# Sample transposes between full units of head 5, a last tile in three pieces, and another order of x tiles and gate units

**Profiler page.** How to read it: one execution, slowest core, us unless ns; L and a number is a source line. 1 busy time by engine, 2 the same in 40 slices (tenths; PEclk the granted TensorE clock), 3 DMA queues, 4 the chain that set the end, 5 groups by cost and what they waited for, 6 DMA issues and landing times.

```text
span 525.0 us, 9168 instructions; the slowest of 8 cores (522.0 to 525.0 us)
## 1 busy us (share of the span) xinstructions
PE 509.3 (97%) x3319; PEld 288.2 (55%) x3319; DVE 299.2 (57%) x631; ACT 175.2 (33%) x254; POOL 90.9 (17%) x121
## 2 busy tenths in 40 slices
PE   7999999999999999999999999998999999999994
PEld 3688545666767767655544455544454444444441
DVE  1545462224585698867588788775575333434533
ACT  2678642111111111144243754554541011111111
POOL 1013121017044180031122200020100000001000
PEclk9999999999999999999999999998999999999999
DMA  7996958908345281450012569987221634434532
GB/s 223 331 344 199 211 114 132 174 7 134 55 82 82 32 138 26 82 82 12 1 51 39 87 107 177 120 125 117 41 45 37 213 145 143 141 131 161 188 138 81
DMA packets 49679, 62.32 MB, mean 119 GB/s; under 512 B 35995, under 2 KB 36363, under 8 KB 49091
## 3 DMA queue, kind: packets, MB, share of 16 engines
q1 hardware_dynamic: 43715, 45.19, 31.5%
q0 software_dynamic: 5632, 16.25, 20.5%
q10 hardware_dynamic: 288, 0.29, 0.2%
HBM read 60.16 MB, written 11.13 MB: 136 GB/s over the span
## 4 chain that ended last, share of the span: by engine, by line
PE 86%; DVE 5%; issue 3%; ACT 3%; DMA 1%; POOL 1%; DVEq 0%; POOLq 0%; SPq 0%; ACTq 0%
PE pp L364 29%; PE pp L409 21%; PE pp L519 20%; PE pp L448 8%; PE pp L422 4%; DMA s_xf<-x 1%; DVE s_smv L909 1%; PE pp L348 1%; PE pp L473 1%; ACT s_sl L702 1%; DVE s_sml L922 1%; ACT s_xT L609 1%; POOL s_sml L1210 1%; ACT s_junk L599 0%; PE pp L402 0%
## 5 line engine op out<-in xcount | busy, mean ns | idle before, releaser
L364 PE MATMUL pp<-s_xT,s_ring 128*128 128x512 bf16 (+2 forms) x1088 | 176.5, 319 | 4.6 <-DVE s_ug L961 1.9
L364 PEld LDWEIGHTS pp<-s_xT,s_ring 128*128 128x128 bf16 x1088 | 93.0, 98 | 83.3 <-issue 8.0
L409 PE MATMUL pp<-s_ring,s_xT 128*128 128x512 bf16 x384 | 85.0, 379 | 0.0
L409 PEld LDWEIGHTS pp<-s_ring,s_xT 128*128 128x128 bf16 x384 | 54.6, 145 | 25.7
L519 PE MATMUL pp<-s_WO,s_mixA 128*128 128x512 bf16 x256 | 60.5, 379 | 0.0
L519 PE MATMUL pp<-s_WO,s_mixB 128*128 128x512 bf16 x256 | 60.5, 379 | 0.0
L635 ACT ACTIVATE s_th<-pp 128x512 f32<-128x512 f32 x32 | 19.2, 598 | 110.6 <-PE pp L409 110.6
L865 DVE SCALAR_TENSOR_TENSOR s_X<-s_th,pp 128x256 bf16<-128x256 f32 x64 | 24.0, 415 | 51.6 <-ACT s_th L635 51.4
L725 ACT ACTIVATE s_yjunk<-s_yb 128x1024 bf16<-128x1024 f32 (+1 forms) x16 | 16.9, 1056 | 89.7 <-DVE s_yb L1044 89.7
L519 PEld LDWEIGHTS pp<-s_WO,s_mixB 128*128 128x128 bf16 x256 | 25.1, 98 | 30.2
L519 PEld LDWEIGHTS pp<-s_WO,s_mixA 128*128 128x128 bf16 x256 | 24.9, 98 | 30.0 <-issue 0.2
(11 more groups left out here) (124 smaller groups left out, 504.4 us busy)
## 6 DMA issues: line engine op xcount, KB each, us to landing
s_xf<-x SPq DMA_DIRECT2D x16, 512.0 KB, 15.1
s_ring<-w_in POOLq DMA_DIRECT2D x16, 512.0 KB, 8.0
s_yb<-x SPq DMA_DIRECT2D x16, 512.0 KB, 4.0
y<-s_yb SPq DMA_DIRECT2D x15, 512.0 KB, 2.9
s_wst<-w_in SPq DMA_DIRECT2D x4, 1024.0 KB, 15.9
s_WO<-w_out POOLq DMA_DIRECT2D x8, 512.0 KB, 8.5
s_vW<-w_in POOLq DMA_DIRECT2D x4, 512.0 KB, 10.7
s_st<-st SPq DMA_DIRECT2D x4, 480.0 KB, 10.6
```

Source lines behind the costliest of these rows:

```text
L364: ins = pe.matmul(out=bk[:, j * 512:j * 512 + n], lhsT=ring[:, s, k, j * 128:(j + 1) * 128], rhs=xT[:, k, col:col + n], start=(k == 0), st ...
L409: ins = pe.matmul(out=bk[:, j * 512:(j + 1) * 512], lhsT=xT[:, k, 2 * u + j:SEQ:PH], rhs=w, start=(k == 0), stop=(k == 7))
```

**Timings so far.**

| | before |
|---|---|
| time, median of 3 runs (lowest to highest) | 527.0 us (525.58 to 527.14) |
| profiled execution, its own time | 526.59 us |
| its span, slowest core (all cores) | 525.0 us (522.0 to 525.0) |
| granted TensorE clock, by core 0 to 7 | 0.994, 0.994, 0.995, 0.997, 0.994, 0.997, 0.997, 0.997 |
| TensorE busy | 509.3 us, 97% |
| VectorE, ScalarE, GpSimd busy | 299.2, 175.2, 90.9 us |
| the chain that ended last: TensorE, VectorE, issue, ScalarE | 86%, 5%, 3%, 3% |

**Reference program.**

```python
def _layer(x, conv_buf, chunk_len, norm_g, w_in, conv_w, conv_b, a_ln_g, a_ln_b,
           b_ln_g, b_ln_b, w_s, b_s, w_out):
    h = _rmsnorm(x, norm_g)
    z = h @ w_in                       # 1024 -> 6144
    a_val, a_gl, a_gate, b_u, b_v, b_gate = jnp.split(z, ...)
    a_in = a_val * jax.nn.sigmoid(a_gl)
    a_seq = jnp.concatenate([conv_buf, a_in], axis=1)
    a_conv = _depthwise_conv_valid(a_seq, conv_w, conv_b)          # width 31
    a_out = jax.nn.silu(_layernorm(a_conv, a_ln_g, a_ln_b)) * jax.nn.silu(a_gate)
    vn = _layernorm(b_v, b_ln_g, b_ln_b)
    gated = _spatial_gate(vn in chunks of 128 and 8 heads, w_s, b_s)
    b_out = b_u * gated * jax.nn.silu(b_gate)
    y = x + jnp.concatenate([a_out, b_out], axis=-1) @ w_out       # 2048 -> 1024
    return y, a_seq[:, -30:], b_v[:, -chunk_len:]
# a final RMSNorm follows; the layer is run on the prompts and on one new position of each sample
```

**Change tried.** Three things. In head 5 the samples' transposes are issued after the first full unit and no longer after head 4's unit of 16 samples; the two VectorE instructions that read them, the SiLU and the product follow later too, and slf moves to another place in SBUF. The last row tile is computed as 512, 256 and 256 columns, the last 256 in a PSUM tile of their own; each piece is added, squared and multiplied by the final gain as it comes, and the last scaling is a plain multiplication, one half on VectorE and one on ScalarE. In the first stage x tiles 4 and 5 are loaded ahead of weight slot 2, the gate units are reordered, 4 of 7 warm matmuls around the third transposes go, and the scaling of tiles 8 to 15 has the next tile's scale issued ahead of the present tile's product. Declarations of semaphores and of small tiles are left out below.

```diff
@@ -59,7 +59,7 @@
-G_ORDER = [(0, 0), (1, 0), (0, 1), (1, 1), (2, 0), (2, 1), (3, 0), (3, 1), (0, 2), (1, 2), (2, 2), (3, 2), (0, 3), (1, 3),
+G_ORDER = [(0, 0), (1, 0), (0, 1), (1, 1), (2, 0), (0, 2), (1, 2), (2, 1), (2, 2), (3, 0), (3, 1), (3, 2), (0, 3), (1, 3),
            (2, 3), (3, 3), (0, 4), (1, 4), (2, 4), (3, 4), (0, 5), (1, 5), (0, 6), (1, 6), (2, 5), (3, 5), (2, 6), (3, 6)]
@@ -177,7 +177,7 @@
         cbB = at("cbB", r5 + 26720, [128, D], F32)
-        slf = at("slf", r5 + 24768, [128, 8, NS], F32)
+        slf = at("slf", r5 + 28896, [128, 8, NS], F32)
         yt2 = at("yt2", r5 + 28896, [128, 2, 8, 128], BF16)
@@ -201,6 +201,7 @@
         fgB = at("fgB", r_xt + 16384, [128, D], F32)
+        ylz = at("ylz", r_xt + 27648, [128, D], F32)
         yjunk = at("yjunk", r_xt + 20480, [128, D], BF16)
@@ -518,9 +521,19 @@
                                         rhs=WO[:, k, half * 512:(half + 1) * 512], start=(k == 0), stop=(k == 15))
-                    if n == 16 and half == 0:
-                        ins.then_inc(pe_oh, 1)
                 ins.then_inc(pe_o, 1)
+
+            def out_proj_last():
+
+                bk = pairs.take(pe, ("o", 15), dve_ya, 17)
+                bk2 = pairs.take(pe, ("o", "last"), dve_ya, 17)
+                pe.wait_ge(dve_mb, 39)
+                for c, n, out in ((0, 512, bk[:, 0:512]), (512, 256, bk[:, 512:768]), (768, 256, bk2[:, 0:256])):
+                    for k in range(16):
+                        m = mixA if k < 8 else mixB
+                        ins = pe.matmul(out=out, lhsT=m[:, k % 8, 1920:2048], rhs=WO[:, k, c:c + n],
+                                        start=(k == 0), stop=(k == 15))
+                    ins.then_inc(pe_oh if c < 768 else pe_o, 1)
@@ -532,22 +545,22 @@
             gate(1, 1)
+            x_transposes(2)
+            pe.wait_ge(act_sg, 2)
+            warm(3)
             gate(2, 0)
-            gate(2, 1)
-            pe.wait_ge(act_sg, 5)
-            warm(4, 2)
-            x_transposes(2)
-            warm(3, 2)
-            gate(3, 0)
-            gate(3, 1)
             gate(0, 2)
             gate(1, 2)
+            gate(2, 1)
+            gate(2, 2)
+            gate(3, 0)
             x_transposes(3)
-            gate(2, 2)
+            gate(3, 1)
             gate(3, 2)
-            for s in range(3):
-                gate(s, 3)
+            gate(0, 3)
+            gate(1, 3)
             x_transposes(4)
+            gate(2, 3)
             gate(3, 3)
@@ -579,15 +592,16 @@
                     head_in(h, b)
+                    if b == 0 and h == 5:
+                        y_transposes_sample()
                     if b == 0 and h == 0:
...
                 head_in(h, 4)
-                if h == 4:
-                    y_transposes_sample()
-            for n in range(17):
+            for n in range(16):
                 out_proj(n)
+            out_proj_last()
@@ -712,10 +726,19 @@
                 act.activation(out=yjunk[:, 0:512], in_=yb[:, 0, 0:512], func=AF.Square,
-                               accum_out=ylast[:]).then_inc(act_yh, 1)
+                               accum_out=ylast[:, 0:1]).then_inc(act_yh, 1)
+                act.wait_ge(dve_yh, 3)
+                act.activation(out=yjunk[:, 512:768], in_=yb[:, 0, 512:768], func=AF.Square,
+                               accum_out=ylast[:, 1:2]).then_inc(act_yh, 1)
                 act.wait_ge(dve_ya, 17)
-                act.activation(out=yjunk[:, 512:1024], in_=yb[:, 0, 512:1024], func=AF.Square,
+                act.activation(out=yjunk[:, 768:1024], in_=yb[:, 0, 768:1024], func=AF.Square,
                                accum_out=yss[:, 16:17]).then_inc(act_ys, 1)
+
+            def y_apply_last():
+
+                act.wait_ge(dve_yz, 1)
+                act.wait_ge(pool_y, 17)
+                act.activation(out=ylz[:, 512:1024], in_=ylz[:, 512:1024], func=AF.Copy, scale=yr[:, 16:17]).then_inc(act_yf, 1)
@@ -735,33 +758,33 @@
             x_out(1)
+            mean_square(4)
+            mean_square(5)
             gate(1, 0)
             gate(0, 1)
-            mean_square(4)
             gate(1, 1)
-            mean_square(5)
+            x_out(2)
             gate(2, 0)
+            gate(0, 2)
+            mean_square(6)
+            gate(1, 2)
+            mean_square(7)
             gate(2, 1)
-            x_out(2)
-            mean_square(6)
+            mean_square(8)
+            gate(2, 2)
+            mean_square(9)
             gate(3, 0)
-            mean_square(7)
+            mean_square(10)
+            x_out(3)
             gate(3, 1)
-            gate(0, 2)
-            mean_square(8)
-            gate(1, 2)
-            x_out(3)
-            mean_square(9)
-            gate(2, 2)
-            mean_square(10)
+            mean_square(11)
             gate(3, 2)
-            mean_square(11)
+            mean_square(12)
             gate(0, 3)
-            mean_square(12)
+            mean_square(13)
             gate(1, 3)
-            mean_square(13)
+            x_out(4)
             gate(2, 3)
-            x_out(4)
             mean_square(14)
@@ -801,7 +824,7 @@
                         ln_silu(2 * CHUNKS[h, b] + 1)
-                    if h == 5 and b == 2:
+                    if h == 6 and b == 0:
                         ln_silu_sample()
@@ -810,8 +833,9 @@
             y_square_last()
-            act.wait_ge(dve_yf, 18)
-            act.dma_start(out=y_d[1920:2048, 512:1024], in_=yb[:, 0, 512:1024]).then_inc(d_yo[0], 16)
+            y_apply_last()
+            act.wait_ge(act_yf, 1)
+            act.dma_start(out=y_d[1920:2048, 512:1024], in_=ylz[:, 512:1024]).then_inc(d_yo[0], 16)
@@ -1024,6 +1048,15 @@
+            def sample_affine():
+                dve.wait_ge(pe_yts, 1)
+                bk = bf16_of(pairs.of["yts"])
+                dve.tensor_tensor(out=slf[:], in0=bk[:, 0:128].rearrange("p (c s) -> p c s", s=NS),
+                                  in1=alg.unsqueeze(2).broadcast_to([128, 8, NS]), op=ALU.mult).then_inc(dve_slf, 1)
+                dve.wait_ge(dve_slf, 1)
+                dve.tensor_tensor(out=slf[:], in0=slf[:], in1=alb.unsqueeze(2).broadcast_to([128, 8, NS]),
+                                  op=ALU.add).then_inc(dve_slf, 1)
+
             def mix_a(c):
@@ -1055,20 +1088,33 @@
                                   op=ALU.add).then_inc(dve_yh, 1)
+                dve.wait_ge(dve_yh, 1)
+                dve.tensor_tensor(out=ylz[:, 0:512], in0=yb[:, 0, 0:512], in1=fgB[:, 0:512], op=ALU.mult)
                 dve.wait_ge(act_yh, 1)
-                dve.tensor_scalar(out=yhalf[:], in0=ylast[:], scalar1=1.0 / D, scalar2=EPS, op0=ALU.mult,
+                dve.tensor_scalar(out=yhalf, in0=ylast[:, 0:1], scalar1=1.0 / D, scalar2=EPS, op0=ALU.mult,
                                   op1=ALU.add).then_inc(dve_yh, 1)
+                dve.wait_ge(pe_oh, 2)
+                dve.tensor_tensor(out=yb[:, 0, 512:768], in0=bk[:, 512:768], in1=yb[:, 0, 512:768],
+                                  op=ALU.add).then_inc(dve_yh, 1)
+                dve.wait_ge(dve_yh, 3)
+                dve.tensor_tensor(out=ylz[:, 512:768], in0=yb[:, 0, 512:768], in1=fgB[:, 512:768], op=ALU.mult)
                 dve.wait_ge(pe_o, 17)
-                dve.tensor_tensor(out=yb[:, 0, 512:1024], in0=bk[:, 512:1024], in1=yb[:, 0, 512:1024],
+                dve.tensor_tensor(out=yb[:, 0, 768:1024], in0=pairs.of["o", "last"][:, 0:256], in1=yb[:, 0, 768:1024],
                                   op=ALU.add).then_inc(dve_ya, 1)
+                dve.wait_ge(act_yh, 2)
+                dve.scalar_tensor_tensor(out=yhalf, in0=ylast[:, 1:2], scalar=1.0 / D, in1=yhalf, op0=ALU.mult,
+                                         op1=ALU.add).then_inc(dve_yh, 1)
+                dve.wait_ge(dve_ya, 17)
+                dve.tensor_tensor(out=ylz[:, 768:1024], in0=yb[:, 0, 768:1024], in1=fgB[:, 768:1024],
+                                  op=ALU.mult).then_inc(dve_yz, 1)
                 dve.wait_ge(act_ys, 17)
-                dve.wait_ge(dve_yh, 2)
-                dve.scalar_tensor_tensor(out=yms[:, 16:17], in0=yss[:, 16:17], scalar=1.0 / D, in1=yhalf[:], op0=ALU.mult,
+                dve.wait_ge(dve_yh, 4)
+                dve.scalar_tensor_tensor(out=yms[:, 16:17], in0=yss[:, 16:17], scalar=1.0 / D, in1=yhalf, op0=ALU.mult,
                                          op1=ALU.add).then_inc(dve_ym, 1)
                 dve.wait_ge(pool_y, 17)
-                for c in (0, 512):
-                    dve.scalar_tensor_tensor(out=yb[:, 0, c:c + 512], in0=yb[:, 0, c:c + 512], scalar=yr[:, 16:17],
-                                             in1=fgB[:, c:c + 512], op0=ALU.mult, op1=ALU.mult).then_inc(dve_yf, 1)
+                dve.wait_ge(dve_yz, 1)
+                dve.tensor_scalar(out=ylz[:, 0:512], in0=ylz[:, 0:512], scalar1=yr[:, 16:17], scalar2=None,
+                                  op0=ALU.mult).then_inc(dve_yf, 1)
@@ -1094,12 +1140,12 @@
             x_out(1)
```

(33 more changed lines are left out.)

**Predicted.** The prediction took TensorE, busy 97% of the span, as the bound. Head 5 (about 3.6 us), first stage (1.5) and end (0.3) sum to 5.4 us: 527.0 less 5.4 is 521.6 us, range 519.4 to 524.4.

**After the run.** Change in run time: -0.88%.

The kernel took 522.04 us (median of 4 runs, 521.73 to 522.79) against 526.93 us (525.58 to 527.14) for the kernel before: the ratio is 0.9912, 95% interval 0.9900 to 0.9924, so 4.9 us less.

The account below looks back on a forecast made before the run.

Parts of the forecast that it names:

- a wait and the clock after it at head 5's start: Head 5's first unit: TensorE's 1.9 us wait goes, and 1.7 us more where the clock fell; about 3.6 us saved.
- the other cores gain less: Head 5: cores at a mean clock of 0.997 should gain less, but they end earlier now.
- The transposes' tile at its new place: Head 5: the transposes' tile falls due three units later, about when VectorE has read it.
- the strongest way to a slower kernel: Slot 2 late, same wait at head 5's fourth unit, no gain at end: about 529 us; slower by over 0.3%: 0.05.
- a late weight slot 2: First stage, slower case: TensorE idles before slot 2's unit as long as in head 5 now, losing clock too (3.6 us).
- The first stage: Four warm matmuls (1.03 us) go, a 1.02 us wait closes, slot 2 may give 0.5 us back: 1.5 us saved.
- a closed wait of 1.02 us: First stage: the wait for ScalarE's copy of the fifth transposes should close, since two units, not one, now follow them.
- the late weight slot 2: First stage: slot 2 lands about 3.5 us later, just as its unit wants it, which may give 0.5 us back.
- The end: Last tile: last addition ends some 0.6 us later, scalings of 1.42 us become two side by side of about 0.6; 0.3 us saved.

**Why the prediction was right.**

**The main cause, as forecast: a wait and the clock after it at head 5's start.** The four PSUM tiles go round in turn. By taking one, the samples' transposes moved head 5's first unit on to the tile of head 4's fourth unit, which VectorE had still to read, behind two SiLUs of 4.2 us on ScalarE. With the transposes moved behind head 5's first full unit, and nothing else of the change, the kernel took 523.70 us against 527.34, ratio 0.9933 (0.9919 to 0.9948): 3.6 us of a measured total of 4.9. The forecast for this step was 3.6 us, of which 1.9 was the wait and 1.7 the clock. The wait was 1.82 to 1.94 us on all 8 cores of the kernel before; the loss of clock struck four of them (32 matmuls in 8.75 us, not 7.07) and those four had the longest spans, 523.5 to 525.0 us. That the other cores gain less, but set no bound, since they ended earlier, held too: from before to after the whole change the spans of those four fell by some 4.9 us on the mean and those of the other four by 3.6, and all of them now end between 518.4 and 520.2 us.

That the tile's turn and not the transposes' own time was the cost is shown by leaving them in place and moving only the SiLUs, with VectorE's products behind them, one unit earlier: the wait fell from about 1.9 to 0.7 us, no core lost clock at head 5, and the kernel took 524.72 us, ratio 0.9953.

**The transposes' tile at its new place.** The forecast was that it falls due about when VectorE has read it. VectorE was done at 365.59 us, the unit that takes the tile was due at about 365.86, and TensorE's matmuls did not wait, though the unit's weight loads did, until 365.71. The same wait three units later, one half of what the forecast named as the strongest way to a slower kernel (the other was a late weight slot 2), did not come, but by some 0.1 us only: "about when" could not tell on which side it would fall, and that part is luck. The stake was small, since waits of 0.7 to 0.8 us cost no clock here.

**The first stage.** Forecast: 1.5 us less, from four warm matmuls and a closed wait of 1.02 us, less half a microsecond for the late weight slot 2. Measured: the samples' convolution, the next landmark, starts 1.32 us earlier on the slowest core, and with this part alone 1.41 us earlier; that kernel took 525.20 us against 527.34, ratio 0.9959 (0.9942 to 0.9977). On the mean of all cores of the six profiled executions the landmark is 1.7 us earlier with the new first stage. The sum was right, one of its terms was not: nothing was lost to slot 2, whose cast waited for no load on any core of the kernel after. Instead the start of the second gate unit varies with the landing of the loads ahead of it, by 1.6 us over the cores of the kernel before and by 2.5 us over those after; between the two slowest cores it differs by 0.8 us, which was not forecast and is no effect of the change.

**The end.** Forecast: 0.3 us saved. The arithmetic up to the last issue came out so: the last addition ends 1.35 us after the last matmul where it was 0.79, thus 0.6 us later as forecast, and the last store is issued 0.36 us earlier. But the span ends 1.0 to 1.2 us behind the landing of that store, on every core of the six profiled executions, and for this landing the forecast had no term: it comes 2.6 us after the issue where it took 2.1. The first of the two stores is issued 3.74 us after the last matmul where it was 3.60, and in both kernels the second lands 2.74 us after that; so the span ended 7.59 us after the last matmul where it had been 7.36. With the last tile's part alone the kernel took 527.56 us against 527.34, ratio 1.0002 (0.9993 to 1.0012): nothing was gained.

The forecast was a gain of 5.4 us, to 521.6 us, and 4.9 us were measured, 522.04 us; the 0.3 us of the end, which did not come, are most of the difference. The three parts timed alone multiply to 0.9894, which with their intervals of 0.1 to 0.2% each agrees with the 0.9912 of the whole.

**What to carry to other kernels.**

Where PSUM tiles are handed out in turn, a small piece of work that takes a whole tile shifts every later unit's turn; ask which reader the next unit then waits for, and put the small piece where that reader is early. Price a wait of TensorE with the clock that may go with it: here 1.9 us of waiting cost the slowest core 3.6. Price the end of a kernel to the landing of the last store, not to its issue: the last of two stores was issued 0.36 us earlier and still landed later, for the first was issued 0.14 us later, and the pair had landed 2.74 us after the first issue either way.

**What the runs showed of the hardware.**

The same wait did not cost every core the same. Over the three profiled executions that keep the wait (the kernel before, the first-stage part alone, the last tile's part alone) it lasted 1.82 to 1.94 us in all 24 records of a core, and 9 of them then had a granted clock below 1.00, others in each execution: cores 0, 1, 2 and 4, then 3, 6 and 7, then 4 and 5. Waits of 1.82 us are found on both sides. After a wait of 0.71 to 0.82 us (the SiLUs one unit earlier) there was none in 8, and without a wait (the transposes moved, alone or with the rest) none in 16. The granted clock is a mean of two levels, full (2.4 GHz) and half (1.2 GHz): a matmul of 512 columns takes 0.216 us at the one, and after the wait on core 4 of the kernel before, the weight loads, one for each, come 0.43 us apart. Each fall made the next 32 matmuls 1.5 to 1.7 us longer. The mean clock of a whole span does not tell such a fall by itself: in the kernel after it is 0.995 to 0.997 though no core lost clock at head 5, because it takes in the time behind the last matmul, where for instance core 0's clock was 0.50 from 514 us on. The Trainium skill, page "TensorE: Matmul & The Clock Gate", section "What's actually happening", says that a monitor sets the array's clock, full or half, by how busy TensorE has been of late, and that the window it looks at runs free and is not reset when a kernel starts. That equal waits end differently from core to core agrees with this, with 9 of 24 here, though no run varied the moment of the wait alone.
